# Norm gains multiplied into the transposed activations instead of into the weight tiles

### What is the reference?

```python
def rms_norm(x, g):
    xf = x.astype(jnp.float32)
    y = xf * lax.rsqrt(jnp.mean(xf * xf, axis=-1, keepdims=True) + RMS_EPS)
    return (y * g.astype(jnp.float32)).astype(x.dtype)
...
    qa, ka, va, qb, kb, vb, qc, kc, vc, fz = jnp.split(h @ w_in, IN_SPLITS, axis=-1)
...
def swiglu(h, w_gate, w_up, w_down):
    return (jax.nn.silu(h @ w_gate) * (h @ w_up)) @ w_down
...
    for l in range(DEPTH):
        qa, ka, va, qb, kb, vb, qc, kc, vc, logf = project(rms_norm(xp, norm_mix[l]), *prj)
        ...
        xp = xp + jnp.concatenate([oa, ob, oc], axis=-1) @ w_out[l]
        xp = xp + swiglu(rms_norm(xp, norm_ffn[l]), w_gate[l], w_up[l], w_down[l])
```

### What was edited?

The gain is multiplied into the transposed activations: VectorE multiplies each transposed row tile, as it leaves PSUM, by the gain into a new SBUF tile `h32` of two buffers, and the split reads `h32`. The PSUM buffer is free for the next transpose after this multiplication instead of after the low part. GpSimd's multiplications of the weights, 48 per layer in `project` and 44 in `feed`, are gone; ScalarE splits a weight tile as soon as it has landed. In `project` the ring of raw weight tiles goes from 4 to 3 and the gain vector is loaded behind them.

```diff
--- before.py
+++ after.py
@@ -249,17 +249,17 @@
 
 
 
-    def __init__(self, ph, k, h_hi, h_lo, xn, pt):
-        self.k, self.h_hi, self.h_lo, self.xn, self.pt = k, h_hi, h_lo, xn, pt
+    def __init__(self, ph, k, gain_row, h_hi, h_lo, xn, h32, pt):
+        self.k, self.gain_row, self.h_hi, self.h_lo, self.xn, self.h32, self.pt = k, gain_row, h_hi, h_lo, xn, h32, pt
         self.mean, self.root, self.rstd = (ph.sb(n, [P, T]) for n in ("mean", "root", "rstd"))
         self.shifted, self.rooted, self.scaled = (ph.sem(n) for n in ("h_shifted", "h_rooted", "h_scaled"))
-        self.normed, self.turned, self.hi_made, self.ready = (
-            ph.sem(n) for n in ("h_normed", "h_turned", "h_hi_made", "h_ready"))
+        self.normed, self.turned, self.gained, self.hi_made, self.ready = (
+            ph.sem(n) for n in ("h_normed", "h_turned", "h_gained", "h_hi_made", "h_ready"))
 
     def parts(self, i):
 
         span = slice(i * P, (i + 1) * P)
-        return (self.pt[:, i % 2, :].rearrange("p (k n) -> p k n", k=KD), self.h_hi[:, :, span], self.h_lo[:, :, span])
+        return (self.h32[:, i % 2, :].rearrange("p (k n) -> p k n", k=KD), self.h_hi[:, :, span], self.h_lo[:, :, span])
 
     def dve_start(self, dve):
         dve.tensor_scalar(self.mean[:], self.k["ms"][:], 1.0 / D_MODEL, EPS, ALU.mult, ALU.add).then_inc(self.shifted, 1)
@@ -281,18 +281,26 @@
     def pe_turn(self, pe, i):
         pe.wait_ge(self.normed, i + 1)
         if i >= 2:
-            pe.wait_ge(self.ready, i - 1)
+            pe.wait_ge(self.gained, i - 1)
         for c in range(KD):
             last = pe.transpose(self.pt[:, i % 2, c * P:(c + 1) * P], self.xn[:, i % 2, c * P:(c + 1) * P], self.k["ident"][:])
         last.then_inc(self.turned, 1)
 
+    def dve_gain(self, dve, i):
+        dve.wait_ge(self.turned, i + 1)
+        if i >= 2:
+            dve.wait_ge(self.ready, i - 1)
+        dve.tensor_tensor(self.parts(i)[0], self.pt[:, i % 2, :].rearrange("p (k n) -> p k n", k=KD),
+                          self.gain_row[:].unsqueeze(2).broadcast_to([P, KD, P]), ALU.mult).then_inc(self.gained, 1)
+
     def act_hi(self, act, i):
         h, hi, _ = self.parts(i)
-        act.wait_ge(self.turned, i + 1)
+        act.wait_ge(self.gained, i + 1)
         split_hi(act, hi, h).then_inc(self.hi_made, 1)
 
     def dve_lo(self, dve, i):
         h, hi, lo = self.parts(i)
+        dve.wait_ge(self.gained, i + 1)
         dve.wait_ge(self.hi_made, i + 1)
         split_lo(dve, lo, h, hi).then_inc(self.ready, 1)
 
@@ -442,7 +450,7 @@
     h_hi, h_lo = ph.sb("h_hi", [P, KD, TOK], F32R), ph.sb("h_lo", [P, KD, TOK], F32R)
     gain = ph.sb("gain", [P, KD])
 
-    RAW, RING = 4, 12
+    RAW, RING = 3, 12
     LEAD = 2
     GATES = (GATE_BLOCK + 1) * T + 2
     w_raw = ph.sb("w_raw", [P, RAW, 512])
@@ -457,12 +465,12 @@
     acc = ph.ps("acc", [P, 2, 512])
     turn = ph.ps("turn", [P, 2, 512])
     pt = ph.ps("pt", [P, 2, D_MODEL])
-    xn, h32 = ph.sb("xn", [P, 2, D_MODEL]), ph.sb("h32", [P, 2, 804])
-    norm = NormTranspose(ph, k, h_hi, h_lo, xn, pt)
+    xn, h32 = ph.sb("xn", [P, 2, D_MODEL]), ph.sb("h32", [P, 2, D_MODEL])
+    norm = NormTranspose(ph, k, gain, h_hi, h_lo, xn, h32, pt)
     gates = GateSums(nc, ph, t, k, layer, xn, h32, pt)
     g_in, qg_in, done = ph.sem("g_in"), ph.sem("qg_in"), ph.sem("done")
     w_came = [ph.sem(f"w_came{i}") for i in range(RAW)]
-    w_gained, w_high, w_cut, w_used = (ph.sem(n) for n in ("w_gained", "w_high", "w_cut", "w_used"))
+    w_high, w_cut, w_used = (ph.sem(n) for n in ("w_high", "w_cut", "w_used"))
     squared, summed_h, shifted_h, rooted_h, inverse_h, gained, made = (
         ph.sem(n) for n in ("squared", "summed_h", "shifted_h", "rooted_h", "inverse_h", "gained", "made"))
     stored = [ph.sem(f"stored{i}") for i in range(4)]
@@ -511,10 +519,10 @@
                 dst = t["qkT"][GAIN_AT[b]:GAIN_AT[b] + n * P, i * P:(i + 1) * P].rearrange("(x p) n -> p x n", p=P)
                 sp.dma_start(dst, tT[:, m % 4, 0:n * P].rearrange("p (x n) -> p x n", n=P)).then_inc(qk_stored[m % 4], 16)
 
+            for s in range(RAW):
+                load(s)
             with nc.allow_non_contiguous_dma(reason="gain vectors"):
                 sp.dma_start(gain[:], t["norm_mix"][layer].rearrange("(k p) -> p k", p=P)).then_inc(g_in, 16)
-            for s in range(RAW):
-                load(s)
             for s in range(RAW, KD):
                 load(s)
             for name, c, heads, width, _ in GAINS:
@@ -557,14 +565,6 @@
             sp.wait_ge(f_stored, 32)
             sp.wait_ge(gates.stored, 48)
 
-        @block.gpsimd
-        def _(pool):
-            pool.wait_ge(g_in, 16)
-            for s in range(SLOTS):
-                n = width_of(s // KD)
-                pool.wait_ge(w_came[s % RAW], 16 * sum(2 if v // KD == GATE_BLOCK else 1 for v in range(s % RAW, s + 1, RAW)))
-                pool.tensor_scalar(w_raw[:, s % RAW, 0:n], w_raw[:, s % RAW, 0:n], gain[:, s % KD:s % KD + 1], None, ALU.mult).then_inc(w_gained, 1)
-
         @block.tensor
         def _(pe):
             def turn_rows(m):
@@ -610,7 +610,7 @@
         def _(act):
             def raise_weights(s):
                 n = width_of(s // KD)
-                act.wait_ge(w_gained, s + 1)
+                act.wait_ge(w_came[s % RAW], 16 * sum(2 if v // KD == GATE_BLOCK else 1 for v in range(s % RAW, s + 1, RAW)))
                 if s >= RING:
                     b, c = divmod(s - RING, KD)
                     if c < KD - 1:
@@ -726,7 +726,10 @@
 
             norm.dve_start(dve)
             norm.dve_scales(dve)
+            dve.wait_ge(g_in, 16)
             for i in range(T + LEAD + 1):
+                if i < T:
+                    norm.dve_gain(dve, i)
                 for s in range(3 * i, min(3 * i + 3, KD)):
                     cut_weights(s)
                 if 1 <= i <= T:
@@ -1348,18 +1351,17 @@
     raw = {n: ph.sb(f"raw_{n}", shape) for n, shape in (("g", [P, KD, P]), ("u", [P, KD, P]), ("d", [P, D_MODEL]))}
     hi = {n: ph.sb(f"hi_{n}", [P, 2] + shape, F32R) for n, shape in (("g", [KD, P]), ("u", [KD, P]), ("d", [D_MODEL]))}
     lo = {n: ph.sb(f"lo_{n}", [P, 2] + shape, F32R) for n, shape in (("g", [KD, P]), ("u", [KD, P]), ("d", [D_MODEL]))}
-    xn = ph.sb("xn", [P, 2, D_MODEL])
+    xn, h32 = ph.sb("xn", [P, 2, D_MODEL]), ph.sb("h32", [P, 2, D_MODEL])
     sg, a32 = xn[:, 0, 0:768].rearrange("p (b n) -> p b n", b=2), xn[:, 1, 0:768].rearrange("p (b n) -> p b n", b=2)
     squares = ph.sb("squares", [P, D_MODEL])
     a_hi, a_lo = ph.sb("a_hi", [P, 2, TOK], F32R), ph.sb("a_lo", [P, 2, TOK], F32R)
     up = ph.ps("up", [P, 2, 2, 512])
     down = ph.ps("down", [P, 4, 512])
-    norm = NormTranspose(ph, k, h_hi, h_lo, xn, down[:].rearrange("p (a b) n -> p a (b n)", a=2))
+    norm = NormTranspose(ph, k, gain, h_hi, h_lo, xn, h32, down[:].rearrange("p (a b) n -> p a (b n)", a=2))
     g_in, squared, y_out = ph.sem("g_in"), ph.sem("squared"), ph.sem("y_out")
     came = {n: ph.sem(f"came_{n}") for n in "gud"}
     high = {n: ph.sem(f"high_{n}") for n in "gud"}
     cut = {n: ph.sem(f"cut_{n}") for n in "gud"}
-    scaled = {n: ph.sem(f"scaled_{n}") for n in "gu"}
     upped, activated, gated, a_high, a_cut, downed, added = (
         ph.sem(n) for n in ("upped", "activated", "gated", "a_high", "a_cut", "downed", "added"))
     src = {"g": t["w_gate"][layer].rearrange("(k p) n -> p k n", p=P),
@@ -1407,16 +1409,6 @@
                 dst = t["y_sample"].rearrange("b s d -> (b s) d") if i == TP else t["y_prompt"][0, i * P:(i + 1) * P, :]
                 sp.dma_start(dst, k["x"][:, i, :]).then_inc(y_out, 16)
             sp.wait_ge(y_out, 16 * T)
-
-        @block.gpsimd
-        def _(pool):
-            def step(f, q):
-                for n in "gu":
-                    pool.wait_ge(came[n], f * 16 + 16)
-                    pool.tensor_tensor(raw[n][:], raw[n][:], gain[:].unsqueeze(2).broadcast_to([P, KD, P]), ALU.mult).then_inc(scaled[n], 1)
-
-            pool.wait_ge(g_in, 16)
-            steps(pool, step)
 
         @block.tensor
         def _(pe):
@@ -1464,10 +1456,7 @@
         @block.scalar
         def _(act):
             def raise_weight(n, f, q):
-                if n == "d":
-                    act.wait_ge(came[n], f * 16 + 16)
-                else:
-                    act.wait_ge(scaled[n], f + 1)
+                act.wait_ge(came[n], f * 16 + 16)
                 if not at(f, 0, 1):
                     act.wait_ge(*((downed, (f - 1) * ND) if n == "d" else (upped, (f - 1) * NT)))
                 split_hi(act, hi[n][:, q], raw[n][:]).then_inc(high[n], 1)
```

### What does the profiler show before the change?

The page is one execution under the profiler, slowest core; times in us unless marked ns, Lnnn a source line. Parts: engine busy times, 40 slices in busy tenths (PEclk is TensorE's granted clock), DMA queues, the critical chain, the costliest instruction groups (busy, mean ns, idle before and its releaser), DMA issues. The chain is left out here.

```text
span 3485.3 us, 50528 instructions
## 1 busy us (share of the span) xinstructions
PE 3209.2 (92%) x18146; PEld 2875.4 (83%) x18146; DVE 1688.8 (48%) x4058; ACT 1076.2 (31%) x2321; POOL 354.5 (10%) x216
## 2 busy tenths in 40 slices
PE   0699899998899999999968997999988999999999
PEld 0589777786799999999957896777778999999998
DVE  0344378644245445445445445784433454454454
ACT  1332266554231111111123225665524111111112
POOL 0222010000010100100012211010001001001000
PEclk9899899998999999999989998999999999999999
DMA  7244554333021111111024445525132111111111
GB/s 175 79 138 137 158 122 107 88 83 117 19 67 37 54 36 36 54 36 36 24 90 127 135 137 139 132 70 131 35 103 67 37 36 54 36 38 52 36 36 61
DMA packets 368395, 274.95 MB, mean 79 GB/s; under 512 B 128546, under 2 KB 336366, under 8 KB 368186
## 3 DMA queue, kind: packets, MB, share of 16 engines
q1 hardware_dynamic: 368218, 272.70, 28.0%
HBM read 195.84 MB, written 78.62 MB: 79 GB/s over the span
## 5 line engine op out<-in xcount | busy, mean ns | idle before, releaser
L1526 DVE TENSOR_TENSOR x<-x,ffn_down 128x512 f32<-128x512 f32 x792 | 509.5, 684 | 0.0
L1548 DVE TENSOR_TENSOR ffn_xn<-ffn_xn,ffn_up 128x384 f32<-128x384 f32 x132 | 73.2, 554 | 752.7 <-ACT ffn_xn L1493 752.7
L410 PE MATMUL ffn_up<-ffn_h_hi,ffn_hi_g 128*128 128x384 f32 x1056 | 355.4, 337 | 2.0 <-DVE ffn_h_lo L243 2.0
L410 PE MATMUL ffn_up<-ffn_h_hi,ffn_hi_u 128*128 128x384 f32 x1056 | 355.2, 336 | 0.0
L412 PE MATMUL ffn_up<-ffn_h_hi,ffn_lo_g 128*128 128x384 f32 x1056 | 354.8, 336 | 0.0
L412 PE MATMUL ffn_up<-ffn_h_hi,ffn_lo_u 128*128 128x384 f32 x1056 | 354.8, 336 | 0.0
L411 PE MATMUL ffn_up<-ffn_h_lo,ffn_hi_g 128*128 128x384 f32 x1056 | 354.8, 336 | 0.0
L411 PE MATMUL ffn_up<-ffn_h_lo,ffn_hi_u 128*128 128x384 f32 x1056 | 354.8, 336 | 0.0
L988 PE MATMUL att_S<-att_kT,att_qT 128*128 128x512 f32 (+3 forms) x864 | 324.1, 491 | 32.7 <-DMA att_qT<-scratch_qkT 25.7
L1493 ACT ACTIVATE ffn_xn<-ffn_up 128x384 f32<-128x384 f32 x132 | 64.9, 492 | 858.5 <-PE ffn_up L412 858.5
L410 PE MATMUL prj_acc<-prj_w_hi,prj_h_hi 128*128 128x384 f32 (+2 forms) x864 | 318.1, 368 | 0.0
(11 more groups left out here) (174 smaller groups left out, 5749.6 us busy)
## 6 DMA issues: line engine op xcount, KB each, us to landing
ffn_raw_g<-in_w_gate SPq DMA_DIRECT2D x44, 512.0 KB, 4.0
ffn_raw_u<-in_w_up SPq DMA_DIRECT2D x44, 512.0 KB, 5.1
ffn_raw_d<-in_w_down SPq DMA_DIRECT2D x44, 512.0 KB, 5.0
scratch_qkv<-prj_nat SPq DMA_DIRECT2D x72, 192.0 KB, 1.9
prj_w_raw<-in_w_in SPq DMA_DIRECT2D x64, 192.0 KB, 2.5
scratch_qkv<-prj_nat SPq DMA_DIRECT2D x36, 256.0 KB, 2.1
att_kT<-scratch_qkT SPq DMA_DIRECT2D x16, 576.0 KB
att_vn<-scratch_qkv SPq DMA_DIRECT2D x16, 576.0 KB, 8.3
```

The costliest lines, as they stand in the source:

```text
L410: pe.matmul(out, l_hi, r_hi, start=first, stop=False)
L1526: dve.tensor_tensor(x, x, down[:, (q * ND + n) % 4, :], ALU.add).then_inc(added, 1)
L1548: dve.tensor_tensor(a32[:, b, :], sg[:, b, :], up[:, b, 1, 0:384], ALU.mult).then_inc(gated, 1)
```

### How fast was the old version?

| | before |
|---|---|
| time, median of 2 runs | 3487.86 us |
| profiled execution: time | 3486.92 us |
| profiled execution: span | 3485.3 us |
| TensorE (PE) busy | 3209.2 us, 92% |
| VectorE (DVE) busy | 1688.8 us, 48% |
| ScalarE (ACT) busy | 1076.2 us, 31% |
| GpSimd (POOL) busy | 354.5 us, 10%, 216 instructions |
| HBM | 79 GB/s over the span |

### Faster or slower?

Slower: a run takes 0.87% more time than it did.

The changed kernel takes 3518.47 us, the median of 2 runs (3516.26 to 3520.67), against 3487.86 us before: 1.0087 times the time before, 95% interval 1.0057 to 1.0115. It is 30.6 us slower.

A forecast was written before the change was run, and what follows sets the result against it. TensorE was taken to bound the kernel in the feed body, so only the norm stages' heads could move. Feed +8 us and project -2 us over both layers gave +6 us, 3494 us, range 3483 to 3504.

The forecast's parts named there:

- the body of the feed stage gives nothing back: Feed stage body: TensorE is busy 793.56 of 799.00 us, so removing GpSimd's 83.39 us there returns nothing.
- the first product of the feed stage would come no later: Feed head: multiplications for row tiles 0 to 3 enter VectorE's queue, but the weight is split 1.9 us sooner; called even.
- the up products would wait about 1.4 us: Feed head: VectorE multiplies tile 4 before making the up weights' low part; about 1.4 us of wait.
- the second block would wait about 2.4 us: Feed head: the low part of tile 5 stands behind the multiplication for tile 6; about 2.4 us of wait.
- the feed sum: Feed heads: an even start plus new waits of about 1.4 and 2.4 us, put at 4 us per layer, 8 for both.
- the project stage was put at -1 us per layer: Project head: may start about 3 us sooner, mostly swallowed by a stall; -1 us per layer.
- a stall behind the loads of the head gains: Project head: VectorE waits for head gains and forget bias, TensorE idles 17.15 us; this swallows the sooner start.
- behind the head, where the forecast said that nothing can move: All four norm stages: only their heads can move, so no gain or loss was counted after them.
- The rival named for a clearly slower kernel: All four heads: VectorE's in-order queue exposes all nine multiplications, 44 us, 3532 us; chance of over 2% slower 0.02.

### Why was the prediction wrong?

The forecast was 6 us more, 3494 us, in a range of 3483 to 3504; the kernel took 3518.47 us against 3487.86. The direction was right, the size five times too small.

**The main cause.** The slowdown sits at the head of the feed stage, 12.1 us in layer one and 12.5 us in layer two of a span that grew by 28.8 us. That stage takes its rows in three blocks, each with 24 gate and then 24 up products per weight tile. There the nine new VectorE multiplications of 1.22 us each come between the transpose and the two halves of a row tile, in an ordered queue in which TensorE waits for the low parts. With the change made in the feed stage alone the kernel took 24.9 us more than the kernel beside it. In layer one those 12.1 us are about 6.3 us of new waits of TensorE (1.57, 2.45 and 2.31 us) and some 6 us of products that ran at the half clock. When the idle stretches were partly filled with transposes that nothing reads, the waits stayed as long (3.48 us from the transposes to the up products in both kernels), but the feed stages came 6.2 and 6.6 us shorter, in layer one at the full clock from the first product on.

**Steps that held.** That the body of the feed stage gives nothing back for 83 us of GpSimd per stage: TensorE runs there without a gap before and after. That the first product of the feed stage would come no later: 15.47 us after the stage's first instruction before, 14.78 after. That the up products would wait about 1.4 us: 1.57. That the second block would wait about 2.4 us: 2.45.

**The step that failed first: the feed sum held only two waits.** It ended at 4 us per layer. It left out a third wait, 2.31 us before the third block. VectorE's first gating product, which frees the PSUM buffer of that block, comes late there: it needs an activation of ScalarE, which stands behind the high part of the last row tile, and ScalarE sat idle 1.40 us until VectorE's last multiplication let it make that part. And it left out the clock. Before the change TensorE's granted clock was 1.00 from the first product on; after it the stretch from the first product to the third block stood at 0.87. The 24 gate products of the first block took 6.59 us for 4.27 and those of the second 5.84. A sum of waits alone gets half of this loss. In the words of the Trainium skill, "TensorE: Matmul & The Clock Gate", Part 1: "the default state is throttled, and activity releases the throttle"; by that rule filled waits would bring the clock back, and the trace of the kernel with the filled waits agrees, 1.00 for 0.87.

**The step that failed second: the project stage was put at -1 us per layer.** It came out at +4.1 and +0.5 us. The stage was forecast to start 3 us sooner and to lose most of that to a stall behind the loads of the head gains. Neither came so: the first product came 1.4 and 1.9 us sooner, and the stall swallowed none of it; TensorE resumed 56.4 us after the stage's first instruction in layer one, 58.3 before, and 46.3 for 50.6 in layer two. More than that was lost behind the head, where the forecast said that nothing can move. What was not priced is the ring of raw weight tiles cut from 4 to 3. At each end of a block of columns four tiles are cut in one go; the fourth waits 4.52 us for its load and holds up the read-outs, so TensorE waits for rows to turn, 8 times and 7.4 us in all. With the ring back at 4 (and one buffer less for the turned tiles) the project stages were 4.8 and 3.2 us shorter than in the changed kernel, and 0.7 and 2.7 us shorter than before the change, where 1 us shorter was forecast. In two more executions of the ring-of-3 stage layer two took 332.4 and 332.9 us, not 328.5, so its price there is rather 3 to 8 us.

**The rival named for a clearly slower kernel** had all nine multiplications exposed in all four heads, 44 us. The total came between, but not in that way: in the project stage they are hidden (with the ring back at 4 it is no longer than before), and in the feed stage the loss per head, 12 us, exceeds their 11 us only because the clock adds to the waits.

**What order and work each do.** Putting the low part ahead of the multiplication in VectorE's feed loop gave back only 2.8 and 3.2 us: VectorE then idles 1.19 us per tile until ScalarE has made the high part. A multiplication that nothing reads, put at the same place in the kernel before, made the feed stages 21.6 and 22.1 us longer, in layer one up to some 3 us of it because its first two took 5.79 us together beside GpSimd's multiplications. So the step hurts both as an entry in the queue and as a link in the chain; neither of the two orders tried on VectorE makes it free. Whether the multiplication would be free on another engine was not tried.

### What carries over to other kernels?

Work taken from an engine that TensorE does not wait for gave nothing back here, and work given to a half idle one is dear where TensorE waits for that engine: look at the heads of the stages, not at the share of the span. Where a change opens gaps on TensorE, add what products near them cost at the lower clock; here that doubled the bill. And price every buffer count that a change gives up to make room: the same ring of 3 cost 17 to 19 us per layer with one more engine between load and split, and 3 to 8 us without it, measured against the ring of 4.

### What did the runs show of the hardware that was not expected?

After idle stretches of 2.45 and 2.31 us, with others in the same head, TensorE's products went from the full to the half clock within five products (from 0.17 to 0.32 us start to start). After one of 1.57 us they stayed at the full clock. The first block, behind a wait of 2.74 us, ran at the half clock because the clock had not risen yet: the eight transposes ahead of that wait took 1.97 us, where eight later ones took 1.03. Transposes whose result nothing reads were enough to bring the clock up before the first product and to keep it up.

The split of the first gate weight on VectorE took 1.81 us before the change, at 949.03 us, while GpSimd's multiplication of the up weights ran (947.87 to 949.77), and 1.22 us after it, at 952.17 us, with GpSimd idle. The Trainium skill, "GPSIMD Engine Reference", section 1, "Specifications", states that GpSimd shares its SBUF interfaces with VectorE and that the two contend where a VectorE instruction has two SBUF inputs; this pair of rows agrees. So does the unread multiplication of two SBUF tiles put into the kernel before: in layer one its first two, beside GpSimd's multiplications, took 5.79 us together, the other seven 1.22 to 1.23 us each. The multiplication by the gain, which reads PSUM, took the same 1.22 us as the subtraction that reads only SBUF.

Attend and mix, the same code in all kernels, took from 519.7 to 525.0 us in the executions traced, for a reason that was not looked for, so a difference of a few us between two whole kernels has to be read by stage, not from the total.
